# Down-projection weights loaded as two neighbouring rows per partition, with matching activation transposes, in a mixture-of-experts layer

## The chip, the cores and the metric

The kernel runs on one core of one Trainium2 chip. The metric is the device time of one execution in microseconds. All data is float32. The weights are read from the chip's high-bandwidth memory (HBM) by 16 DMA engines into the on-chip memory of 128 partitions; TensorE (PE) multiplies, VectorE (DVE), ScalarE (ACT) and GpSimd (POOL) do the rest, and SyncE (SP) issues the transfers.

## The reference

One layer over 256 tokens of width 1024: a mixer (a state-space scan and a gated recurrence from one input projection), a cross-attention into 256 memory tokens, and a mixture of experts, each added to the stream, and a last norm. The change touches the mixture of experts alone. What it computes for the rows `xb` that were routed to expert `e`:

```python
gu = xb @ w_gate_up[e] + b_gate_up[e]              # 1024 x 2048
g_ = jnp.minimum(gu[..., ::2], SWIGLU_LIMIT)
u_ = jnp.clip(gu[..., 1::2], -SWIGLU_LIMIT, SWIGLU_LIMIT)
act = (u_ + 1.0) * (g_ * jax.nn.sigmoid(SWIGLU_ALPHA * g_))
return act @ w_down[e] + b_down[e]                 # 1024 x 1024
```

Each token goes to 4 of 32 experts, and its four results are summed with the gates' weights.

## The kernel before

The first 400 us or so do the mixer and the attention. Then the 32 experts are done two at a time, in 16 pairs; pairs 2 to 15 are one loop on every engine. Each expert has 64 slots for tokens, so the two experts of a pair fill the two halves of TensorE's 128 columns.

**Weights.** A pair needs 24 chunks of 1 MiB: numbers 0 to 7 are the gate and up weights of its first expert, 8 to 15 those of its second, 16 to 23 the down weights of both in turn. A gate-and-up chunk is 128 rows of the matrix, one row of 8 KB to each partition. A down chunk is 256 rows of 4 KB. Before the change partition `p` takes rows `p` and `128 + p` of them, so two runs of 4 KB. All go into a ring of 12 slots of 1 MiB in the on-chip memory (`ring`; in the first pairs four dead tiles serve as further slots). `refill` on SP issues the chunks in the order of their use: ahead of each it waits until TensorE is done with the chunk that held the slot (`used`, which waits on `chunk_used`), then `expert_chunk` issues it. Behind chunk 0 of a pair SP also waits until TensorE has read the biases of the pair before, and loads four rows of biases (`load_biases`).

**TensorE in a pair** (`experts` in the tensor block): the bias of the first expert (L1083), its gate-and-up product over 8 chunks (L1096), the same for the second expert, with the weighted sum of the pair before in its middle (L1072); then `turn_act` for the first expert (four transposes of its 128 x 512 activations, L1112), two transposes of gates (L1129), the gather of the next pair's tokens (`gather`, L1065), `turn_act` for the second expert, the biases of the down product (L1141), and the down product over 8 chunks (L1154). Ahead of each chunk PE waits for its landing (`pair_landed`).

**The order of the down product's inner dimension.** The 1024 activations of a token stand in two halves of 512, one in each half of the partitions of `act_sb`. A transpose takes 128 of the 512 columns and puts them on the 128 partitions, to match one set of 128 rows of the down weights:

```python
f = 2 * c + kk
...
last = pe.matmul(pair_ps[0][SLOTS * b:SLOTS * (b + 1), n * BANK:(n + 1) * BANK],
                 actT[:, b, f % 4, SLOTS * (f // 4):SLOTS * (f // 4 + 1)],
                 weights(p, chunk + b)[:, at:at + BANK], start=False, stop=(f == 7),
                 skip_group_check=True)
```

Which 128 columns a transpose takes must be the same 128 rows that the chunk's part `kk` holds, partition by partition.

Of the kernel before, what the change touches and what calls it, by code (L numbers as in the profile page):

```python
# [12 lines left out]
P = 128  # L13
# [66 lines left out]
def hybrid_trunk_kernel(nc, x, mem, norm_mix, w_in, ssd_conv_w, ssd_conv_b, ssd_dt_bias, ssd_a_log, ssd_d,  # L80
# [3 lines left out]
    with ExitStack() as ctx:  # L84
        def sb(name, shape, dt=F32):
            return ctx.enter_context(nc.sbuf_tensor(name, shape, dt))
# [25 lines left out]
        ident = sb("ident", [P, P])  # L112
# [68 lines left out]
        act_sb = scratch[:, 3328:4352].rearrange("p (b c) -> p b c", b=2)  # L181
# [11 lines left out]
        pair_ps = [misc[:, 2 * n:2 * n + 2, :].rearrange("p b n -> p (b n)") for n in range(2)]  # L193

        def misc_bank(name):
            return misc[:, MISC_AT[name] % 4, :]
# [91 lines left out]
        w_in_v, w_kv_v, w_q_v, w_o_v = (w[0].rearrange("(k p) n -> p k n", p=P) for w in (w_in, w_kv, w_q, w_o))  # L288
        w_out_v = w_out[0].rearrange("(h k p) n -> h p k n", h=2, p=P)
        up_v = w_gate_up[0].rearrange("e (k p) n -> e k p n", p=P)  # L290
        down_v = w_down[0].rearrange("e (c k p) n -> e c p k n", k=2, p=P)

        block = ctx.enter_context(nc.Block())

# [2 lines left out]
        def _(sp_):  # L297
# [41 lines left out]
            def expert_chunk(experts, n, dst, landed):  # L339

                if n < 2 * UP_CHUNKS:
                    e, c = experts[n // UP_CHUNKS], n % UP_CHUNKS
                    src = up_v[bass.ds(e, 1), c].rearrange("e p n -> p (e n)")
                else:
                    e, c = experts[n % 2], (n - 2 * UP_CHUNKS) // 2
                    dst = dst.rearrange("p (k n) -> p k n", k=2)
                    src = down_v[bass.ds(e, 1), c].rearrange("e p k n -> p (e k) n")
                sp_.dma_start(dst, src).then_inc(landed, 16)

            def ring_chunk(experts, n):  # L350
                expert_chunk(experts, n, ring[:, slot_of(n), :], ring_landed[slot_of(n)])
# [13 lines left out]
            for n in range(3):  # L365
                expert_chunk((0, 1), RING + n, extra[n], extra_landed[n])
# [4 lines left out]
            for n in range(DENSE_RING, 8):  # L371
                ring_chunk((0, 1), n)
            sp_.wait_ge(misc_filled, MISC_AT["norm3_0"] + 1)
            expert_chunk((0, 1), RING + 3, extra[3], extra_landed[3])
            sp_.wait_ge(misc_filled, MISC_AT["logits"] + 1)
            load_biases((0, 1))
# [382 lines left out]
        def _(pe):  # L759
# [82 lines left out]
            for s in range(WIDE):  # L842
                in_chunk(0, s)
                if s == 0:
# [3 lines left out]
                    for k in range(KT):  # L848
                        for n, (a, w) in enumerate(((aT_hi, w_dt_hi), (aT_lo, w_dt_hi), (aT_hi, w_dt_lo))):
                            last = pe.matmul(misc_bank("dtT")[0:HEADS, 0:S], w[:, k, :], a[:, k, :],  # L850
                                             start=(k == 0 and n == 0), stop=(k == KT - 1 and n == 2))
                    last.then_inc(misc_filled, 1)
                if s == 1:
                    wait_misc_free(pe, "dt")
                    pe.wait_ge(misc_freed["dve"], frees("dve", "dtT"))
                    for t in range(T):
                        last = pe.transpose(misc_bank("dt")[:, t * HEADS:(t + 1) * HEADS], dtT[:, t * P:(t + 1) * P],
                                            ident[0:HEADS, 0:HEADS])
# [15 lines left out]
            for j in range(KT):  # L874
                wait_misc_free(pe, f"lru{j}")
                bank = misc_bank(f"lru{j}")
                for w in range(2):
                    last = pe.matmul(bank[:, w * S:(w + 1) * S], bd[:, w, j, :], xr[:, j, :], start=True, stop=True)
# [17 lines left out]
            for t in range(T):  # L896
                for half in range(2):
                    name = f"xdt{2 * t + half}"
                    wait_misc_free(pe, name)
                    for j in range(4):  # L900
                        last = pe.transpose(misc_bank(name)[:, j * P:(j + 1) * P],
                                            xsT[:, 4 * half + j, t * P:(t + 1) * P], ident[:, :])
# [37 lines left out]
            for q in range(KV_CHUNKS):  # L940
                c = KV0 + q
# [11 lines left out]
            for n in range(2):  # L953
# [3 lines left out]
                for g in range(2):  # L957
                    for j in range(2):
                        last = pe.matmul(misc_bank(name)[:, g * S:(g + 1) * S], ones, xsT[:, 4 * n + 2 * g + j, :],
                                         start=(j == 0), stop=(j == 1))  # L960
# [82 lines left out]
            for t in range(T):  # L1043
                for k in range(KT):
                    last = pe.matmul(misc_bank("logits")[:, t * EXPERTS:(t + 1) * EXPERTS], xT[:, k, t * P:(t + 1) * P],
                                     wr[:, k, :], start=(k == 0), stop=(k == KT - 1))
# [8 lines left out]
            for t in range(T):  # L1055
                last = pe.matmul(bank[0:EXPERTS, 2 * EXPERTS:2 * EXPERTS + 1], sel[:, t, :], ones[:, 0:1],
                                 start=(t == 0), stop=(t == 1))
# [50 lines left out]

            def turn_act(p, b):
                pe.wait_ge(act_made, p * 2 + b + 1)  # L1110
                for j in range(4):
                    last = pe.transpose(pair_ps[0][:, j * P:(j + 1) * P], act_sb[:, b, j * P:(j + 1) * P], ident[:, :])  # L1112
                last.then_inc(act_turned, 1)

            def experts(p):
# [8 lines left out]

                pe.wait_ge(gu_freed, p * 2 + 1)
                turn_act(p, 0)
                pe.wait_ge(pick_gate_made, p + 1)
                for t in range(T):
# [3 lines left out]
                gather(p + 1)  # L1132
                pe.wait_ge(actT_made, p * 2 + 1)
                turn_act(p, 1)

                pe.wait_ge(actT_made, p * 2 + 2)
# [33 lines left out]
            for t in range(T):  # L1170
                pe.transpose(turned[0:EXPERTS, t * P:(t + 1) * P], rank_tab[:, t, 0:EXPERTS], ident[:, :])
                last = pe.transpose(turned[0:EXPERTS, S + t * P:S + (t + 1) * P], gate_tab[:, t, 0:EXPERTS], ident[:, :])
# [481 lines left out]
```

## Time and profile before

| | us |
|---|---|
| time, median of 3 runs | 1391.98 |
| the three runs | 1391.52, 1391.98, 1395.8 |
| span of the profiled execution, first to last instruction | 1390.1 |
| PE busy in it | 1281.2 (92%) |
| DVE, ACT, POOL busy | 388.6, 242.3, 232.3 |

The profiled execution's own time is its span of 1390.1 us; 1.9 us lie between it and the median of the runs. A busy PE is a PE that has a matmul in its pipeline, at whichever clock was granted to it; it does not say that the matmul ran at full speed.

### The profile page before, as it was taken

To read this page: it belongs to the slowest core of one execution; us is meant where nothing else is said; L and a number is where in the kernel's file an instruction comes from. 1 tells how busy PE (TensorE), PEld (TensorE's weight loads), DVE (VectorE), ACT (ScalarE), POOL (GpSimd) and SP (SyncE) were. 2 spreads that over 40 slices of the span, in tenths; PEclk is the share of its full clock that TensorE was granted. 3 is DMA by queue.
4 is the path that set the end of the run, shared out by engine and by line. 5 is a ranking of instruction groups with operands and counts; after the bars stand their busy time and mean duration, and the time that the engine had idled before them with its cause. 6 is when DMAs were issued, how large, how long until landed. Compare 5 with 4: busy or idle time off the path is not lost.

```text
span 1390.1 us, 17525 instructions
## 1 busy us (share of the span) xinstructions
PE 1281.2 (92%) x6854; PEld 671.6 (48%) x6854; DVE 388.6 (28%) x688; ACT 242.3 (17%) x370; POOL 232.3 (17%) x113
## 2 busy tenths in 40 slices
PE   6889778999989999999999999999999999999997
PEld 6888768898953332333323243332333334332333
DVE  2929996532332111111102111110211011111102
ACT  4475344345320000000000000000000000000001
POOL 6558545585400000000000000000000000000000
PEclk9999999999989899999999999998999989999999
DMA  6534423353869789899999999999999999999994
GB/s 202 170 104 146 127 91 122 122 182 122 329 262 415 272 361 421 349 417 380 416 420 413 423 376 420 417 416 421 410 424 415 418 418 415 420 414 422 416 418 166
DMA packets 120919, 454.30 MB, mean 327 GB/s; under 512 B 8712, under 2 KB 53968, under 8 KB 88080
## 3 DMA queue, kind: packets, MB, share of 16 engines
q1 hardware_dynamic: 118720, 451.40, 81.9%
q0 software_dynamic: 416, 1.20, 0.3%
q10 hardware_dynamic: 1744, 1.14, 0.3%
q8 instruction: 29, 0.48, 0.1%
q14 instruction: 10, 0.08, 0.0%
HBM read 452.66 MB, written 1.05 MB: 326 GB/s over the span
## 4 chain that ended last, share of the span: by engine, by line
PE 77%; DVE 14%; DMA 4%; ACT 3%; issue 3%; DVEq 0%; SPq 0%; ACTq 0%
PE misc L1096 31%; PE misc L1154 17%; PE wide L820 5%; PE misc L1065 5%; DVE xbc L1310 5%; PE misc L1083 4%; PE wide L794 4%; DMA ring<-in_w_gate_up_dram 4%; PE wide L1072 4%; PE misc L1141 2%; DVE kT L1346 2%; DVE scratch L1398 1%; PE wide L806 1%; DVE scratch L1568 1%; DVE scratch L1553 1%
## 5 line engine op out<-in xcount | busy, mean ns | idle before, releaser
L1096 PE MATMUL misc<-ring,scratch 128*64 128x512 f32 x1984 | 453.4, 613 | 1.2 <-DMA ring<-in_w_gate_up_dram 0.9
L1096 PEld LDWEIGHTS misc<-ring,scratch 128*64 128x64 f32 x1984 | 141.2, 141 | 312.4 <-issue 304.1
L456 POOL TENSOR_TENSOR w_lo<-ring,w_hi 128x1024 fp32r<-128x1024 f32 x88 | 223.2, 2554 | 139.5 <-ACT w_hi L545 139.5
L1154 PE MATMUL misc<-ring,scratch 128*64 128x512 f32 x1024 | 236.8, 623 | 0.0
L1552 DVE TENSOR_SCALAR scratch<-misc 128x512 f32<-128x512 f32 x32 | 22.1, 692 | 530.8 <-PE misc L1096 530.8
L1154 PEld LDWEIGHTS misc<-ring,scratch 128*64 128x64 f32 x1024 | 75.2, 143 | 160.5 <-issue 160.5
L545 ACT ACTIVATE w_hi<-ring 128x1024 fp32r<-128x1024 f32 x88 | 92.1, 1053 | 107.2 <-PE wide L794 51.5
L794 PE MATMUL wide<-aT_hi,w_hi 128*128 128x256 f32 x384 | 82.0, 296 | 18.7 <-ACT w_hi L545 18.2
L1568 DVE COPY scratch<-misc 128x512 f32<-128x512 f32 x16 | 11.1, 691 | 251.3 <-PE misc L1154 251.3
L794 PE MATMUL wide<-aT_lo,w_hi 128*128 128x256 f32 x384 | 80.1, 292 | 0.0
L1083 PE MATMUL misc<-kT,mask 1*64 1x512 f32 x256 | 65.8, 632 | 14.6 <-DVE scratch L1568 14.1
L1065 PE MATMUL misc<-scratch,xn 128*128 128x128 f32 x544 | 66.9, 283 | 12.6 <-DVE scratch L1553 10.4
L794 PEld LDWEIGHTS wide<-aT_hi,w_hi 128*128 128x128 f32 x384 | 63.0, 201 | 20.8 <-issue 15.3
L1065 PEld LDWEIGHTS misc<-scratch,xn 128*128 128x128 f32 x544 | 63.8, 196 | 16.5 <-issue 12.5
L1310 DVE SCALAR_TENSOR_TENSOR xbc<-scratch,par,xbc 128x256 f32<-128x256 f32 x72 | 65.1, 944 | 1.3
L726 ACT ACTIVATE scratch<-scratch 128x512 f32<-128x512 f32 x16 | 10.1, 630 | 304.9 <-DVE scratch L1552 304.9
L794 PEld LDWEIGHTS wide<-aT_lo,w_hi 128*128 128x128 f32 x384 | 63.0, 202 | 0.0
L728 ACT ACTIVATE scratch<-misc 128x512 f32<-128x512 f32 x16 | 9.6, 597 | 296.9 <-PE misc L1112 296.9
L794 PE MATMUL wide<-aT_hi,w_lo 128*128 128x256 f32 x384 | 55.6, 288 | 5.9 <-POOL w_lo L456 5.9
L1072 PE MATMUL wide<-scratch 128*128 128x512 f32 x128 | 59.2, 605 | 0.9 <-DVE scratch L1568 0.9
L738 ACT ACTIVATE scratch<-misc 128x512 f32<-128x512 f32 x16 | 9.6, 597 | 268.6 <-PE misc L1154 268.6
L794 PEld LDWEIGHTS wide<-aT_hi,w_lo 128*128 128x128 f32 x384 | 50.5, 195 | 7.6 <-POOL w_lo L456 7.6
(275 smaller groups left out, 1054.8 us busy)
## 6 DMA issues: line engine op xcount, KB each, us to landing
ring<-in_w_gate_up_dram SPq DMA_DIRECT2D x248, 1024.0 KB, 15.3
ring<-in_w_down_dram SPq DMA_DIRECT2D x128, 1024.0 KB, 18.6
ring<-in_w_in_dram SPq DMA_DIRECT2D x20, 1024.0 KB, 5.3
ring<-in_w_kv_dram SPq DMA_DIRECT2D x8, 1024.0 KB, 5.3
ring<-in_w_out_dram SPq DMA_DIRECT2D x8, 1024.0 KB, 5.0
ring<-in_w_q_dram SPq DMA_DIRECT2D x4, 1024.0 KB, 5.0
ring<-in_w_o_dram SPq DMA_DIRECT2D x4, 1024.0 KB, 5.0
xbc<-in_w_gate_up_dram SPq DMA_DIRECT2D x4, 1024.0 KB, 12.6
```

The costliest lines, as they stand in the source:

```text
L456: pool.tensor_tensor(w_lo[:, n % UNITS, :, :], slot_view(slot)[:, KH * half:KH * (half + 1), :], w_hi[:, n % UNITS, :, :], ALU.subtract).t ...
L545: act.activation(w_hi[:, u % UNITS, :, :], slot_view(c % DENSE_RING)[:, KH * half:KH * (half + 1), :], ACT.Copy)\
L794: last = pe.matmul(wide[:, c % WIDE, j * S:(j + 1) * S], w[:, j * P:(j + 1) * P], acts[:, k, :], start=(first and k == 0 and j == 0), stop ...
L820: last = pe.matmul(wide[:, 2 * t + n // 2, at:at + CHUNK_COLS], acts[:, k, t * P:(t + 1) * P], w, start=(first_half and n % 2 == 0 and fir ...
L1065: last = pe.matmul(pair_ps[1][:, k * P:(k + 1) * P], xn[:, t, k * P:(k + 1) * P], pick[:, t, :], start=(t == 0), stop=(t == T - 1))
L1072: last = pe.matmul(wide[:, 2 * t + half, :], put[:, t * P:(t + 1) * P], y_sb[:, half * BANK:(half + 1) * BANK], start=False, stop=False, s ...
L1083: pe.matmul(ps[SLOTS * half:SLOTS * (half + 1), n * BANK:(n + 1) * BANK], ones[32 * b:32 * b + 1, 0:SLOTS], bias_up[32 * b:32 * b + 1, at: ...
L1096: last = pe.matmul(ps[SLOTS * half:SLOTS * (half + 1), n * BANK:(n + 1) * BANK], xsel[:, k, SLOTS * b:SLOTS * (b + 1)], weights(p, chunk)[ ...
L1141: last = pe.matmul(pair_ps[0][SLOTS * b:SLOTS * (b + 1), n * BANK:(n + 1) * BANK], ones[32 * b:32 * b + 1, 0:SLOTS], bias_down[32 * b:32 * ...
L1154: last = pe.matmul(pair_ps[0][SLOTS * b:SLOTS * (b + 1), n * BANK:(n + 1) * BANK], actT[:, b, f % 4, SLOTS * (f // 4):SLOTS * (f // 4 + 1) ...
L1310: last = dve.scalar_tensor_tensor(out=o, in0=src, scalar=par[:, col:col + 1], in1=o, op0=ALU.mult, op1=ALU.add)
L1346: last = dve.tensor_tensor_scan(rb[:, j, :], ab[:, j, :], ib[:, j, :], 0.0, ALU.mult, ALU.add)
```

## The change

The view of the down weights from which the chunks are cut, and the columns that the transposes take, are changed together. Partition `p` of a down chunk now takes rows `2p` and `2p + 1` of its 256, which are neighbours in memory, so one run of 8 KB. Part `kk` of the chunk then holds the rows of one parity, and `turn_act` takes every second column of a block of 256. The sum over the inner dimension is the same in another order.

```diff
-        down_v = w_down[0].rearrange("e (c k p) n -> e c p k n", k=2, p=P)
+        down_v = w_down[0].rearrange("e (c p k) n -> e c p (k n)", k=2, p=P)
...
                     e, c = experts[n % 2], (n - 2 * UP_CHUNKS) // 2
-                    dst = dst.rearrange("p (k n) -> p k n", k=2)
-                    src = down_v[bass.ds(e, 1), c].rearrange("e p k n -> p (e k) n")
+                    src = down_v[bass.ds(e, 1), c].rearrange("e p n -> p (e n)")
                 sp_.dma_start(dst, src).then_inc(landed, 16)
...
             def turn_act(p, b):
                 pe.wait_ge(act_made, p * 2 + b + 1)
+                turns = act_sb[:, b, :].rearrange("s (c p k) -> s c k p", k=2, p=P)
                 for j in range(4):
-                    last = pe.transpose(pair_ps[0][:, j * P:(j + 1) * P], act_sb[:, b, j * P:(j + 1) * P], ident[:, :])
+                    last = pe.transpose(pair_ps[0][:, j * P:(j + 1) * P], turns[:, j // 2, j % 2, :], ident[:, :])
                 last.then_inc(act_turned, 1)
```

No engine's order of instructions changes; only the shape of the 128 down transfers does. On SP, in the queue of the first pairs, the chunks of pair 0 and pair 1 stood so before (a row names the line, the tile that is filled, the tensor it comes from and the shape; `v`, `xbc` and `h` are the dead tiles):

```order
L348 DMA ring<-in_w_gate_up_dram 128x2048 x4
L348 DMA ring<-in_w_down_dram 128x2x1024 x8
L348 DMA v<-in_w_gate_up_dram 128x2048
L348 DMA xbc<-in_w_gate_up_dram 128x2048 x2
L348 DMA h<-in_w_gate_up_dram 128x2048
```

and so they stand now:

```order
L347 DMA ring<-in_w_gate_up_dram 128x2048 x4
L347 DMA ring<-in_w_down_dram 128x2048 x8
L347 DMA v<-in_w_gate_up_dram 128x2048
L347 DMA xbc<-in_w_gate_up_dram 128x2048 x2
L347 DMA h<-in_w_gate_up_dram 128x2048
```

Nothing moved; a down chunk has become a transfer of the same shape as a gate-and-up chunk, and all lines behind it are numbered one lower. The rows of `turn_act` on PE (four matmuls of 128 x 128 at L1112, now at L1112 as well, since a line was added ahead of them) read alike before and after: the step between the columns does not show in them.

## Rows read from the trace of the kernel before

**Rows 1.** The page, part 2: what the DMA engines moved, 40 slices.

```profile
GB/s 202 170 104 146 127 91 122 122 182 122 329 262 415 272 361 421 349 417 380 416 420 413 423 376 420 417 416 421 410 424 415 418 418 415 420 414 422 416 418 166
```

**Rows 2.** Windows, one for each of four pairs: length, engines' busy time, clock, DMA.

```profile
core 0: us, PE busy (x) PEld busy (x) DVE busy (x) ACT busy (x) POOL busy (x), PEclk, DMA share, GB/s
...
839.58:898.17 58.59, 56.24 (x269) 20.97 (x270) 8.81 (x18) 3.21 (x6) 0.00 (x0) 1.00 1.02 418
898.17:958.89 60.72, 58.37 (x269) 21.34 (x270) 8.80 (x18) 3.21 (x6) 0.00 (x0) 0.96 1.02 417
958.89:1020.39 61.50, 59.15 (x268) 21.55 (x270) 8.81 (x18) 3.21 (x6) 0.00 (x0) 0.95 1.01 416
...
1259.79:1321.26 61.47, 58.43 (x269) 20.99 (x270) 8.80 (x18) 3.21 (x6) 0.00 (x0) 0.97 1.02 418
```

**Rows 3.** Waits of PE from 420 to 1255 us: total, times, longest.

```profile
engine line waited for: us in total, times, longest us
...
PE misc L1141 <- ACT scratch L735: 9.6, 14, 0.7
PE misc L1065 <- DVE scratch L1553: 9.1, 14, 0.7
```

**Rows 4.** The same view from 1255 us to the end.

```profile
PE misc L1096 <- DMA ring<-in_w_gate_up_dram: 0.9, 2, 0.6
```

**Rows 5.** Waits of SP's queue over the span.

```profile
SPq L348 <- PE misc L1096: 281.1, 158, 14.2
```

**Rows 6.** Line L348, chunk 0 of two pairs, six pairs apart: issue, time to landing.

```profile
L348 SPq DMA_DIRECT2D ring<-in_w_gate_up_dram x1: 3262/3262/3262, 929.4 to 929.4; - x1
DMA to landing us min/median/max: 18.9/18.9/18.9
...
L348 SPq DMA_DIRECT2D ring<-in_w_gate_up_dram x1: 4637/4637/4637, 1295.2 to 1295.2; - x1
DMA to landing us min/median/max: 20.3/20.3/20.3
```

**Rows 7.** Windows in which only gate-and-up chunks, or only down chunks, land.

```profile
953.00:985.00 32.00, 31.00 (x118) 9.32 (x116) 4.02 (x9) 1.23 (x2) 0.00 (x0) 0.89 1.01 421
988.00:1004.00 16.00, 14.65 (x88) 7.51 (x86) 4.79 (x9) 1.99 (x4) 0.00 (x0) 1.00 1.03 410
1049.00:1066.00 17.00, 15.65 (x92) 7.84 (x90) 4.79 (x9) 1.99 (x4) 0.00 (x0) 1.00 1.03 412
```

**Rows 8.** PE's timeline over the last three pairs: start, us, line, operation.

```profile
start us, us, engine line op out<-in xcount [idle before <-releaser]
...
1201.13 13.95 PE L1096 MATMUL misc<-ring,scratch 128*64 128x512 f32 x64
1215.02 1.93 PE L1083 MATMUL misc<-kT,mask 1*64 1x512 f32 x8
...
1224.10 10.52 PE L1096 MATMUL misc<-ring,scratch 128*64 128x512 f32 x48
...
1242.90 13.95 PE L1154 MATMUL misc<-ring,scratch 128*64 128x512 f32 x64
...
1259.72 12.33 PE L1096 MATMUL misc<-ring,scratch 128*64 128x512 f32 x56
...
1274.48 1.93 PE L1083 MATMUL misc<-kT,mask 1*64 1x512 f32 x8
...
1283.56 10.88 PE L1096 MATMUL misc<-ring,scratch 128*64 128x512 f32 x48
...
1302.73 15.59 PE L1154 MATMUL misc<-ring,scratch 128*64 128x512 f32 x64
...
1321.19 12.24 PE L1096 MATMUL misc<-ring,scratch 128*64 128x512 f32 x56
...
1335.67 1.93 PE L1083 MATMUL misc<-kT,mask 1*64 1x512 f32 x8
...
1344.75 10.88 PE L1096 MATMUL misc<-ring,scratch 128*64 128x512 f32 x48
```

**Rows 9.** Lines L1112, L1552 and L1568: duration in ns, min/median/max.

```profile
L1112 PEld LDWEIGHTS misc<-ident,scratch x128: 138/141/146, 438.2 to 1361.0; 128*128 128x128 f32 x128
...
L1552 DVE TENSOR_SCALAR scratch<-misc x32: 691/692/692, 422.6 to 1355.7; 128x512 f32<-128x512 f32 x32
...
L1568 DVE COPY scratch<-misc x16: 691/691/692, 460.6 to 1379.6; 128x512 f32<-128x512 f32 x16
```

## The prediction, made before the changed kernel was run

> **What bounds the kernel now.** The change touches only the expert stage, from about 400 us to the end, so I read that stage, DMA first. The page's row of GB/s shows the DMA engines running at 410 to 424 GB/s in every slice from the 25th to the last but one [rows 1]. That looks like a kernel bound by its transfers, and a faster transfer would then be worth its full size. The windows by pair tell another story. A pair on PE takes 58.59 us where the granted clock is 1.00 (2.4 GHz) throughout, and 60.72 or 61.50 us where it is 0.96 or 0.95 in the mean; the three add up to 180.81 us, and in each of them PE stands idle for the same 2.35 us (length minus busy) [rows 2]. So what makes one pair longer than another is not waiting but stretches at the lower of the clock's two levels (1.2 GHz). The view of waits confirms it: up to 1255 us PE's waits of some weight in the loop are those on ScalarE and VectorE, 0.7 us once a pair each [rows 3], and no wait on a transfer of weights is among them. Only behind 1255 us, in the last two pairs, does PE wait for a gate-and-up chunk [rows 4]. And SP's queue waits for PE to free a slot, 281.1 us over the span at L1096 alone [rows 5]: through most of the stage the ring is what is full.
>
> Two rates that nearly agree explain this. Chunk 0 of one pair was issued at 929.4 us and landed 18.9 us later, at 948.3; that of the pair six later landed at 1295.2 + 20.3 = 1315.5 [rows 6]. That is (1315.5 - 948.3) / 6 = 61.2 us for the transfers of a pair, against 180.81 / 3 = 60.3 us for a pair on PE. The transfers started ahead and lose about 0.9 us of their lead with each pair. The lead is used up just as the kernel ends.
>
> How much PE loses by that is read from its timeline [rows 8]. The first expert's product, from its start to the next bias, takes 1215.02 - 1201.13 = 13.89 us where nothing is late. In the last two pairs it takes 1274.48 - 1259.72 = 14.76 and 1335.67 - 1321.19 = 14.48, so 0.87 and 0.59 us more. The second piece of the other expert's product takes 10.52 us undisturbed and 10.88 in each of the last two pairs, 0.36 more each time. Together 0.87 + 0.59 + 0.36 + 0.36 = 2.18 us is all that PE waits for weights.
>
> **The change part by part.** *The transfers.* The 128 down chunks keep their bytes and their place in the queue; each is now one run of 8 KB per partition, the shape in which gate-and-up chunks already move in this kernel, so their rows are the price. Where only gate-and-up chunks land, the engines move 421 GB/s; where only down chunks land, 410 and 412 [rows 7]. Eight down chunks are 8.39 MB: 8.39 / 0.411 = 20.4 us before, 8.39 / 0.421 = 19.9 us after, 0.5 us less per pair. The transfers of a pair then need about 60.7 us instead of 61.2, and the lead shrinks by 0.4 us a pair, not by 0.9. Over the eleven pairs from the fifth on, in which the engines run at full rate, the lead at the end is some 5 us larger than before. The late chunks were late by 0.9 us at most, so they are in time.
>
> What follows for PE is bounded from two sides. If only the waits go, the gain is the whole 2.18 us. But without the waits PE reaches each place at another time, and the clock falls elsewhere. The round of three pairs of 58.59, 60.72 and 61.50 us [rows 2] comes a second time; a third round begins with the pair at 1201.13 us [rows 8] and is broken by the waits. Unbroken, the last pair but one would take 60.72 instead of 61.47 us, 0.75 less; the last one would start with 61.50 - 58.59 = 2.9 us lost to the clock, but would save its waits of 0.95 and the slow down product, which I take at 15.59 - 13.95 = 1.6 us from the pair before it [rows 8], a net loss of 0.3. So the other end is a gain of about 0.5 us. I take a value between them, 1 us.
>
> By the Trainium skill (DMA: Bandwidth & Descriptors, Specifications) transfers run at line rate from 512 bytes on; both run lengths lie far above that, so by the rule nothing is saved in the queue and the sum is 0. The trace does not agree with it in this range: 410 to 412 against 421 GB/s [rows 7].
>
> *The transposes.* Eight of 128 x 128 per pair now load their stationary operand from every second column, a step of 8 bytes in each partition. No operand of PE is read so in the trace of before. The nearest rows are VectorE's: L1552 reads every second float of a PSUM tile of 128 x 512 in 692 ns, L1568 a contiguous one in 691 [rows 9]. Nothing by that row. The bound above is that each load takes twice its 141 ns [rows 9]: 4 x 0.141 = 0.56 us more for each `turn_act`. That of the first expert lies under PE's wait of 0.65 us (9.1 / 14) for VectorE ahead of the gather [rows 3]. That of the second has no cover: ScalarE's copy waits for it, and PE at L1141 waits for the copy; 16 x 0.56 = 9 us. Below nothing is excluded, since the same columns are read in the same number. I take 0, as the one row of that step size shows, and keep 9 us for the range. If the first one's cover were gone it would cost another 9 us; nothing in the change takes it away.
>
> *SP's queue.* The instructions and waits are the same in number and order; chunk 0 of the next pair, the bias loads and the 15 chunks behind them are issued when PE frees slots, as before. If PE is on time, they are issued up to 2 us earlier at the end, which nobody waits for.
>
> **The sum.** Against the profiled execution, 1390.1 - 1 = 1389.1 us; with the 1.9 us that lie between its span and the median of the runs, 1391.0. A measurement of this kernel can tell about 0.3% from no change, 4.2 us, which is also the spread of the three runs before. So the forecast is that no change will be seen.
>
> **The rivals.** *The transfers are the bound after all.* If PE's 60.3 us a pair were itself set by the landing of chunks in a way that the waits do not show, all 16 pairs would gain 0.45 to 0.5 us: 1391.98 - 16 x 0.45 = 1384.8. For it speaks the row of GB/s, and that the two periods lie within 1 us. Against it stands the pair of 58.59 us (25.17 MB in that time would be 430 GB/s, more than any slice shows), and that no wait on weights shows before 1255 us. Chance 0.13.
>
> *The strided loads cost time.* Each second `turn_act` then delays ScalarE's copy and the down product, up to 16 x 0.56 = 9 us, so up to 1400. It decides the sign beyond 0.3% from (4.2 + 1) / 16 = 0.33 us a turn on, loads of some 220 ns instead of 141. For it speaks that no row of PE shows such a step; against it VectorE's two rows. Chance 0.09.
>
> *The change does nothing for the queue*, because the 2.5% between the windows of rows 7 comes from something else than the length of the runs (the down chunks land while the bias loads and the gather run, for one). Then 1392. Chance 0.08.
>
> *The clock falls in another pattern.* A fall costs about 1.6 us a time, and the pairs differ by 0 to 2.9 us through it alone [rows 2]. If a small shift at the stage's start puts PE in another round, three falls more or less make 5 us either way, 1387 to 1396. For it speaks the run of 1395.8 among the three; against it that nothing ahead of 1255 us should shift. Chance 0.1, both ways alike.
>
> **How the numbers follow.** The forecast has 0.6: 1389.5 to 1392, 1391.0 its value. Slower than 1396.2 are two thirds of the strided case (0.06) and 0.04 of the clock's; faster than 1387.8 are the bound case (0.13) and 0.04 of the clock's; the rest, 0.73, is within 0.3%. The range goes down to 1384, which takes in the bound case, and up to 1397, which takes in a clock that falls three times more and a strided load at half its bound (1391 + 4.5 = 1395.5); it leaves out a load at its full bound.
>
> **What the profile would show.** The windows in which down chunks land at 420 GB/s or more (first step); no wait of PE on a gate-and-up chunk behind 1255 us, and first products of 13.9 us in the last pairs, or longer ones only at a clock of 0.5 (second step); L1112's loads at 141 ns (third step); pairs of 58.6 us wherever the clock is at 1.00, so that the product's time is unchanged. The prediction is wrong if pairs at full clock are shorter than 58.6 us, if loads at L1112 are well above 200 ns, or if the number of falls of the clock from 470 to 1255 us differs.

## The result: slower by 0.4%

| | before | changed |
|---|---|---|
| median of 20 runs, us | 1391.85 | 1400.3 |
| lowest to highest | 1384.46 to 1396.3 | 1379.99 to 1404.34 |
| span of the profiled execution | 1390.1 | 1398.3 |
| mean granted clock in it | 0.960 | 0.952 |

The ratio of the changed kernel to the one before is 1.0041, with a 95% interval of 1.0021 to 1.0061; the two medians over all 20 runs differ by 8.45 us, 0.6%. The ratios in this document leave out runs more than 1.5% above the fastest of the same kernel; some kernels below have two groups of runs some 20 us apart, so their medians over all runs are given too. The forecast was 1391.0 us and no change that can be seen; the time lies above its range, 1384 to 1397.

**The transfers did what was forecast.** In windows of the changed kernel in which only gate-and-up chunks land (first row) and only down chunks land (the others), the engines now move the same:

```profile
1014.00:1046.00 32.00, 31.00 (x139) 9.79 (x136) 4.01 (x9) 1.23 (x2) 0.00 (x0) 1.00 1.01 424
...
992.00:1008.00 16.00, 14.74 (x88) 7.84 (x86) 4.79 (x9) 1.98 (x4) 0.00 (x0) 1.00 1.02 422
1052.00:1068.00 16.00, 14.74 (x88) 7.67 (x84) 4.79 (x9) 1.99 (x4) 0.00 (x0) 1.00 1.01 422
```

Down chunks went from 410 and 412 GB/s [rows 7] to 422. The waits of PE behind 1255 us, in the same view as [rows 4], hold no transfer any more:

```profile
PE misc L1082 <- DVE scratch L1568: 2.1, 2, 1.0
PE misc L1141 <- ACT scratch L734: 1.4, 2, 0.7
PE misc L1064 <- DVE scratch L1553: 1.1, 2, 0.6
```

**The loads of the transposes did not.** Line L1112 of the changed kernel, duration in ns min/median/max, against 138/141/146 in [rows 9]:

```profile
L1112 PEld LDWEIGHTS misc<-ident,scratch x128: 195/208/219, 439.5 to 1370.9; 128*128 128x128 f32 x128
```

A load of every second column takes 208 ns instead of 141. Directly that costs little. The first turn lies under PE's wait ahead of the gather, which is 1.1 us for two pairs now where it was 0.65 us for one; the four matmuls of a second turn take 0.64 us in PE's timeline against 0.60. The windows by pair of the changed kernel, as in [rows 2], tell how little, and where the time went instead (length, busy times, then the granted clock, the DMA's share and GB/s):

```profile
844.51:903.18 58.67, 56.36 (x269) 21.14 (x270) 8.80 (x18) 3.21 (x6) 0.00 (x0) 1.00 1.01 422
903.18:964.15 60.97, 58.71 (x269) 21.54 (x269) 8.80 (x18) 3.21 (x6) 0.00 (x0) 0.96 1.01 422
964.15:1025.47 61.32, 59.06 (x269) 21.72 (x270) 8.80 (x18) 3.21 (x6) 0.00 (x0) 0.96 0.98 408
1025.47:1085.87 60.40, 58.14 (x268) 21.55 (x270) 8.80 (x18) 3.21 (x6) 0.00 (x0) 0.97 1.01 422
1085.87:1148.36 62.49, 60.23 (x268) 21.83 (x270) 8.80 (x18) 3.21 (x6) 0.00 (x0) 0.94 1.00 414
1148.36:1209.73 61.37, 59.10 (x268) 21.70 (x270) 8.80 (x18) 3.21 (x6) 0.00 (x0) 0.96 0.95 396
```

A pair at full clock takes 58.67 us instead of 58.59. Sixteen times 0.08 is 1.3 us, and 8 are to be explained. The rest is the clock. (A *fall* is a stretch at the lower level; a *round* is three pairs that follow each other.) In the kernel before, the three pairs that follow those of [rows 2] repeat their round; these are its windows:

```profile
1020.39:1078.98 58.59, 56.24 (x269) 20.97 (x270) 8.80 (x18) 3.21 (x6) 0.00 (x0) 1.00 1.02 418
1078.98:1139.60 60.62, 58.27 (x269) 21.35 (x269) 8.80 (x18) 3.21 (x6) 0.00 (x0) 0.97 1.02 417
1139.60:1201.20 61.60, 59.25 (x269) 21.58 (x270) 8.80 (x18) 3.21 (x6) 0.00 (x0) 0.95 1.02 417
```

One pair in three runs at 1.00 there, and the round takes 180.81 us. In the changed kernel one round is like that (180.96 us), and the next has no pair at 1.00: 60.40, 62.49 and 61.37 us, 184.26 together. That is 3.4 us more in one round. Another such piece is the very first pair: its down product falls to the lower level, 16.85 us instead of 13.94 (the chain of the changed kernel, then of the one before):

```profile
448.30 16.85 PE misc L1154 x64
```

```profile
446.60 13.94 PE misc L1154 x64
```

The products of the first pair started 1.2 us later (409.91 against 408.68 us in the two chains), those of the second 4.6 us (474.08 against 469.47), those of the pair at 844.51 4.9 us, those at 1209.73 8.5 us, and the spans differ by 8.2. So the loss came in two steps of 3.4 and 3.6 us, each with a fall of the clock that the other kernel did not have there, on top of 1.2 us from ahead of the stage, which the change does not touch. These are two single executions, and neither step alone is a mark of the change. The profiled run of g2 below, a kernel as fast as the one before, has the fall in the first pair too (its down product takes 16.80 us), and the kernel before has rounds without a pair at 1.00 as well, as that of 184.15 us from 655.43 to 839.58 us. What differs is how many such rounds there are; the experiments have to show where they come from.

### The profile page after: what moved, and what is told of

The parts are those of the page before. It is cut to its first block, busy times and chain, and to the rows that moved or that the text cites. A ratio compares the mean times of both kernels' runs of the same rounds, so it can differ in the third digit from the quotient of the medians.

```text
span 1398.3 us, 17525 instructions
## 1 busy us (share of the span) xinstructions
PE 1292.5 (92%) x6854; PEld 678.4 (49%) x6854; DVE 387.8 (28%) x688; ACT 242.4 (17%) x370; POOL 232.4 (17%) x113
## 4 chain that ended last, share of the span: by engine, by line
PE 81%; DVE 14%; ACT 3%; issue 2%; DMA 0%; DVEq 0%; ACTq 0%
PE misc L1095 33%; PE misc L1154 17%; PE wide L819 5%; PE misc L1064 5%; PE misc L1082 5%; DVE xbc L1310 5%; PE wide L793 4%; PE wide L1071 4%; PE misc L1141 2%; DVE kT L1346 2%; DVE scratch L1398 1%; PE wide L805 1%; DVE scratch L1568 1%; DVE scratch L1553 1%; ACT scratch L734 1%
## 5 line engine op out<-in xcount | busy, mean ns | idle before, releaser
L1552 DVE TENSOR_SCALAR scratch<-misc 128x512 f32<-128x512 f32 x32 | 22.1, 691 | 533.8 <-PE misc L1095 533.8
L1568 DVE COPY scratch<-misc 128x512 f32<-128x512 f32 x16 | 11.1, 692 | 255.3 <-PE misc L1154 255.3
```

## The experiments

Two theories. *Strided loads*: the transposes' loads, 208 ns instead of 141, are what makes the kernel slower, by way of the clock. Rival, *transfers*: chunks that land earlier, and at other moments, shift PE and its clock. A second question lies under the first: do the loads bring the clock down because PE multiplies less while it loads, or because they make a pair 0.03 to 0.08 us longer?

### Each part alone, and the order made elsewhere

e1 keeps the new transfers and takes the transposes back; e2 the reverse:

```diff
 # e1: the changed kernel, with
-pe.transpose(..., turns[:, j // 2, j % 2, :], ident[:, :])
+pe.transpose(..., act_sb[:, b, j * P:(j + 1) * P], ident[:, :])
 # e2: the kernel before, with
-pe.transpose(..., act_sb[:, b, j * P:(j + 1) * P], ident[:, :])
+pe.transpose(..., turns[:, j // 2, j % 2, :], ident[:, :])
```

> The down chunks are loaded with two neighbouring rows per partition, and the transposes take contiguous columns as before, so activations and rows of the weights do not belong together and the sums are other sums. If the strided loads of the transposes are what made the changed kernel slower: loads at L1112 back at 141 ns, pairs of 58.59 us at full clock, and a time like that before or up to 2 us less, 1390 to 1392. If the transfers are it (chunks that land earlier, at other moments): 1398 to 1402, as in the changed kernel.

> The transposes take every second column, and the down chunks are loaded in two runs of 4 KB as before (sums of other pairs, as in the run beside it). If the strided loads are the cause: loads at L1112 of 208 ns, and 1398 to 1402. If the transfers are: 1390 to 1393, with the loads at 208 ns all the same.

e1: 1390.55 us, ratio 0.9989 (0.9972 to 1.0006). e2: 1398.9 us, ratio 1.0046 (1.0028 to 1.0064), with loads of 209 ns and pairs of 58.62 to 58.67 us at full clock. Both came out as the theory of the strided loads said: with them alone the whole loss is there, and the transfers alone cost nothing that can be seen. (The trace of e2 is that of its fastest run, 1383.84 us; the other twelve lie at 1396.8 to 1402.7. More on it below.)

e3 does the whole computation with the new transfers, and lets VectorE put the columns in order as it reads them out of PSUM (the memory into which TensorE writes its results), so that the transposes load contiguous columns:

```diff
-halves = pair_ps[b].rearrange("p (f w) -> p w f", w=2)
+halves = pair_ps[b].rearrange("p (c q k w) -> p w c k q", c=2, k=2, w=2)
+g_out, u_out = (x.rearrange("p (c k q) -> p c k q", c=2, k=2) for x in (g_sb, u_sb))
```

> The whole computation, with two neighbouring rows per partition: VectorE puts the columns in the order of the weights when it reads the gate-and-up product out of PSUM (a step of 16 bytes instead of 8 there), so that the transposes load contiguous columns. If the strided loads are the cause: L1112 at 141 ns, L1552 at 692 ns, 1390 to 1392. If the transfers are the cause: 1398 to 1402. If the larger step costs VectorE time ahead of the gather: L1552 and L1553 above 692 ns, and 16 times the difference more.

1390.34 us, ratio 0.9978 (0.9959 to 0.9997). Lines L1111 (the transposes) and L1552 (VectorE's read, now with a step of 16 bytes in PSUM), ns min/median/max:

```profile
L1111 PEld LDWEIGHTS misc<-ident,scratch x128: 138/141/146, 440.7 to 1360.3; 128*128 128x128 f32 x128
```

```profile
L1552 DVE TENSOR_SCALAR scratch<-misc x32: 691/692/693, 425.1 to 1355.0; 128x512 f32<-128x512 f32 x32
```

The larger step costs VectorE nothing, the loads are back at 141 ns, and the kernel is faster than the changed one and a little faster than the one before.

### Length without strided loads, first try

e4 is the kernel before with one transpose of the second turn done twice:

```diff
+if b == 1:
+    last = pe.transpose(pair_ps[0][:, 3 * P:4 * P], act_sb[:, b, 3 * P:4 * P], ident[:, :])
```

> The kernel before, with the last of the four transposes of the second turn done twice, so that a pair is longer by about 0.1 us without any strided load. If a small lengthening of a pair is enough to bring the clock down in more pairs: 1398 to 1403, with more stretches at half clock than before. If it takes the strided loads themselves (PE less busy while it loads): 16 x 0.1 = 1.7 us more than before, 1393 to 1394.

1394.66 us, ratio 1.0008 (0.9987 to 1.0028); a pair at full clock took 58.69 us. Five of its 12 runs lie at 1388 to 1389.5 and seven at 1393.5 to 1398. The median lies just above the range of the second case, 1393 to 1394, and below that of the first, so taken alone it speaks against length. The runs that follow show that 0.04 us is enough; why 0.10 us does less is not shown.

### One turn at a time

f1 makes the first expert's turn strided (with its down weights in runs of 8 KB), f2 the second's; the other expert is as before. Both do the whole computation.

```diff
+if n % 2 == 0:      # f2: == 1
+    src = near_v[bass.ds(e, 1), c].rearrange("e p n -> p (e n)")
+else:
+    dst = dst.rearrange("p (k n) -> p k n", k=2)
+    src = down_v[bass.ds(e, 1), c].rearrange("e p k n -> p (e k) n")
```

> The whole computation. The first expert of a pair has its down weights in runs of 8 KB and its turn strided; the second expert is as before. The first turn lies under PE's wait for VectorE ahead of the gather. If a pair only suffers where its length grows, this one should be as before or a little faster: 1389 to 1393. If it is the time in which PE loads and does not multiply that brings the clock down, wherever it lies, part of the 8 us should stand: 1394 to 1400.

> The whole computation, with the second expert's turn strided and its down weights in runs of 8 KB; the first expert is as before. The second turn has no cover. If what counts is the length of a pair (0.04 to 0.08 us more): 1397 to 1401. If it is loading without multiplying, in both turns alike: about half of the 8 us, 1394 to 1398.

f1: 1389.43 us, ratio 0.9972 (0.9952 to 0.9991), pairs of 58.59 us at full clock. f2: four runs at 1380.5 to 1381.0 and three at 1402.1 to 1403.1, with pairs of 58.62 us. f1 came out as length would have it; f2 as neither of its forecasts said. So strided loads under the wait do no harm; those that lengthen the pair split the runs into two groups, one above the kernel before and one below it. The profiled run of f2 is one of those at 1402: three rounds of three pairs after each other at 184.3 us,

```profile
659.97:844.22 184.25, 177.20 (x800) 64.83 (x802) 26.41 (x54) 9.64 (x18) 0.00 (x0) 0.95 1.00 410
844.22:1028.53 184.31, 177.21 (x801) 64.84 (x802) 26.41 (x54) 9.64 (x18) 0.00 (x0) 0.95 1.00 410
1028.53:1212.79 184.26, 177.21 (x801) 64.84 (x802) 26.41 (x54) 9.64 (x18) 0.00 (x0) 0.95 0.99 410
```

### Length alone, both ways

The test that settles it leaves loads and transfers alone. ScalarE's copy behind the second turn is made 48 columns longer (g1, from e3) or shorter (g2, from the changed kernel), which takes 0.04 us:

```diff
 # g1
-act.activation(actT[:, 1, :, :].rearrange("p j c -> p (j c)"), pair_ps[0][:, 0:BANK], ACT.Copy)
+act.activation(scratch[:, 4864:4864 + BANK + 48], pair_ps[0][:, 0:BANK + 48], ACT.Copy)
 # g2: BANK - 48 in both places
```

> The whole computation with contiguous transposes and runs of 8 KB (as in e3), and ScalarE's copy behind the second turn 48 columns longer than it needs to be, about 0.04 us, so that a pair at full clock takes 58.63 us as with the strided loads. If the length of a pair decides how often the clock falls: more pairs with falls than in e3, and a median of 1396 to 1402, or two groups of runs near 1381 and 1402. If the strided loads themselves do it: as e3 plus 0.6, 1390 to 1392.

> The changed kernel, strided loads and all, with ScalarE's copy behind the second turn 48 columns shorter (those activations are left out and old ones stand in their place), about 0.04 us, so that a pair at full clock takes 58.59 us again. If the length of a pair decides: 1388 to 1392, with loads at L1112 still at 208 ns. If the strided loads themselves bring the clock down: 1397 to 1401.

g1: 1400.21 us over its 12 runs (seven at 1399.9 to 1405.3, five at 1380.9 to 1386.4), with contiguous loads. Its ratio is 0.9988 (0.9944 to 1.0032); what tells it from e3 is not a mean but its two groups, since no run of e3 or of the kernel before beside g1 lies above 1397. Its copy, its loads, and two of its rounds of three pairs:

```profile
L734 ACT ACTIVATE scratch<-misc x16: 637/637/637, 446.3 to 1376.2; 128x560 f32<-128x560 f32 x16
```

```profile
L1111 PEld LDWEIGHTS misc<-ident,scratch x128: 137/141/144, 440.5 to 1375.8; 128*128 128x128 f32 x128
```

```profile
842.76:1027.03 184.27, 177.09 (x800) 64.56 (x802) 26.41 (x54) 9.76 (x18) 0.00 (x0) 0.95 0.99 410
1027.03:1211.31 184.28, 177.10 (x801) 64.58 (x802) 26.41 (x54) 9.76 (x18) 0.00 (x0) 0.95 0.99 410
```

g2: 1390.01 us, ratio 0.9984 (0.9962 to 1.0007), with the strided loads in place:

```profile
L734 ACT ACTIVATE scratch<-misc x16: 557/557/557, 444.8 to 1361.7; 128x464 f32<-128x464 f32 x16
```

```profile
L1112 PEld LDWEIGHTS misc<-ident,scratch x128: 195/207/219, 438.9 to 1361.3; 128*128 128x128 f32 x128
```

```profile
840.35:898.93 58.58, 56.36 (x268) 21.14 (x270) 8.80 (x18) 3.17 (x6) 0.00 (x0) 1.00 1.01 422
...
840.35:1021.19 180.84, 174.12 (x800) 64.41 (x802) 26.41 (x54) 9.52 (x18) 0.00 (x0) 0.97 1.01 418
1021.19:1201.99 180.80, 174.12 (x801) 64.44 (x802) 26.40 (x54) 9.52 (x18) 0.00 (x0) 0.97 1.00 417
```

40 ns more in ScalarE's copy, and a kernel without any strided load runs at the changed kernel's times in seven of twelve runs; 40 ns less, and the changed kernel is as fast as the one before. The strided loads act through the length of the pair.

All runs together bear this out. Of the 69 runs of the six kernels whose pairs have 0.03 to 0.08 us more (changed, e2, f2, f3, g1, g4), 50 lie above 1397 us; of the 60 runs of e1, e3, f1, g2 and h2, none does, and of the 125 of the kernel before, one. The profiles agree. Behind the first pair the length of 14 pairs can be read in each; of these, four run at full clock in e1, e3, f1, g2 and h2, three in the kernel before, two in the changed kernel, f3 and g4, one in f2 and none in g1.

But the length moves the odds and does not fix the pattern. The profiled run of e2, its fastest, has loads of 209 ns and pairs of 58.62 us, and still four pairs at full clock and rounds as short as those of the kernel before:

```profile
527.91:708.82 180.91, 174.12 (x800) 64.41 (x802) 26.41 (x54) 9.64 (x18) 0.00 (x0) 0.97 0.99 404
708.82:889.83 181.01, 174.13 (x800) 64.42 (x802) 26.40 (x54) 9.64 (x18) 0.00 (x0) 0.97 1.02 417
```

h2 goes 40 ns further down, from e3:

> As e3 (contiguous transposes, runs of 8 KB), with ScalarE's copy behind the second turn 48 columns shorter, so a pair 0.04 us shorter than in the kernel before, 58.55 us at full clock (those activations are left out). If a shorter pair always means fewer falls: under 1389, towards 1381. If the time only follows whether rounds of three pairs come out at 180.8 us or longer, and 58.59 is already short enough: 1388 to 1392, as e3.

1388.77 us, ratio 0.9976 (0.9962 to 0.9991), pairs of 58.55 us: where the two cases meet, but close to e3 and 8 us from 1381. The time does not follow the length smoothly:

| pair at full clock, us | kernels | median of all runs, us |
|---|---|---|
| 58.55 | h2 | 1388.8 |
| 58.59 | before, e1, e3, f1, g2 | 1389.4 to 1393.3 |
| 58.62 to 58.67 | changed, e2, f3, g4; g1 by its copy | 1398.3 to 1400.3 |
| 58.62 | f2 | four at 1381, three at 1402 |
| 58.69 | e4 | 1394.7, in two groups |

### A larger step

g4 is the kernel before with transposes that take every fourth column.

> The kernel before with transposes that take every fourth column (other columns than the weights' rows, so other sums): the price of a larger step. If a load's time grows with the step: L1112 well above 208 ns, 300 or more, and a pair longer by 0.1 to 0.3 us. If any step costs the same: 208 ns, and a time as in e2, 1397 to 1401.

Line L1112 of g4, ns min/median/max; 1399.19 us in the median of 10 runs (four at 1384.5 to 1390.6, six at 1397.6 to 1404.3), ratio 1.0032 (0.9994 to 1.0071):

```profile
L1112 PEld LDWEIGHTS misc<-ident,scratch x128: 195/211/219, 436.9 to 1368.3; 128*128 128x128 f32 x128
```

A step of four costs what a step of two costs.

### Taking the idle places away

f3 adds two matmuls of 128 x 256 to the changed kernel where PE waits around the turns. f4 is e3 with the second expert's gate-and-up bias issued at the start of a pair, where PE waits 1.0 us. g3 is both together. h1 is g3 with the old transfers and the old order.

```diff
 # f3
+pe.matmul(pair_ps[0][:, BANK + S:2 * BANK], ident[:, :], mask3[:, 0:S], start=True, stop=True)
 # f4, in experts(p) of the tensor block
+pe.wait_ge(xsel_made, p + 1)
+up_bias(p, 1)
...
-up_bias(p, 1)
 gate_up(p, 1)
```

> The changed kernel with one matmul of 128 x 256 added ahead of the two transposes of gates and one behind the second turn, each of 0.45 us, where PE otherwise waits for VectorE and ScalarE; their results go to a part of PSUM that is written over before it is read. If the clock falls because PE does too little around the turns, there are fewer stretches at half clock and the time is 1360 to 1385, below both kernels, although PE has more to do. If the falls come only from where a pair lies in time, the time is 1396 to 1405.

> The whole computation: the columns put in order by VectorE, runs of 8 KB, contiguous transposes, and the bias of the second expert's gate-and-up product issued at the start of a pair, where PE otherwise waits 1.0 us for the copies out of PSUM. A pair at full clock takes 57.6 instead of 58.6 us. If only that 1.0 us counts: 1390 - 16 = 1374. If the idle time also brought the clock down, less than that, until the transfers (60.6 us a pair) hold PE: 1365 to 1375, with waits on gate-and-up chunks. If these waits bring the clock down in their turn: 1376 to 1388.

> The whole computation: f4 with the two added matmuls of f3, so that none of PE's three idle places in a pair is left as it was. If idle time around the turns is what brings the clock down: no or few falls, pairs held by the transfers, 1365 to 1380. If the falls follow the length of a pair, or the gather with its short matmuls is enough for them: 1385 to 1395.

> The whole computation as in g3 (no idle place of PE left as it was), but with the down weights in two runs of 4 KB and the columns in their old order. In g3 the transfers hold PE from about 770 us on, ten pairs. If the longer runs are worth 0.5 to 0.6 us a pair wherever the transfers are the bound: g3 plus 5 to 8 us, 1384 to 1387. If the difference between the rates comes from something else than the length of the runs: as g3, 1379 to 1380.

f3 came out as its second case said: 1398.31 us (seven runs, one at 1380.3 and six at 1396.6 to 1403.7; ratio 0.9999, 0.9949 to 1.0049). Fuller idle places around the turns do not by themselves keep the clock up. f4 came out in none of its cases: 1390.94 us, ratio 0.998 (0.9957 to 1.0002). It removed 1.0 us of waiting from each pair and got nothing for it; the clock falls in every pair, and three pairs take as long as the bad round above:

```profile
829.21:890.65 61.44, 60.09 (x268) 21.83 (x270) 8.80 (x18) 3.21 (x6) 0.00 (x0) 0.92 0.99 411
890.65:952.10 61.45, 60.10 (x269) 21.84 (x270) 8.80 (x18) 3.21 (x6) 0.00 (x0) 0.92 0.99 410
952.10:1013.53 61.43, 60.08 (x268) 21.81 (x270) 8.80 (x18) 3.21 (x6) 0.00 (x0) 0.92 0.99 411
```

g3 is the fastest: 1379.33 us, ratio 0.9915 (0.9883 to 0.9948), its six runs within 1.3 us. That is in the range which its first case gave, idle time as the cause, but what that case named did not follow: the clock still falls, 0.960 in the mean as in the kernel before. Here PE does wait for the transfers, and its pairs are uneven because of that:

```profile
PE misc L1095 <- DMA ring<-in_w_gate_up_dram: 16.6, 30, 0.6
```

```profile
882.00:944.32 62.32, 60.21 (x273) 21.96 (x274) 8.80 (x18) 3.32 (x6) 0.00 (x0) 0.95 1.01 422
944.32:1003.26 58.94, 56.80 (x273) 21.17 (x274) 8.80 (x18) 3.32 (x6) 0.00 (x0) 1.00 1.01 422
1003.26:1063.93 60.67, 57.34 (x273) 20.99 (x274) 8.80 (x18) 3.33 (x6) 0.00 (x0) 1.00 1.01 422
```

h1: 1383.69 us, ratio 0.9929 (0.9917 to 0.9942), 4 us above g3 by the medians, where 5 to 8 were expected. The interval of its ratio lies within that of g3, so the ratios do not tell the two apart. Nor are the 4 us the transfers' alone: from 1004.88 to 1250.80 us PE of h1 does not wait for a transfer at all, and its clock is 0.92 there, as in f4, although its idle places are filled as in g3. What the traces do show is the queue's part: over the nine pairs from 757 us on, chunk 0 of a pair landed every 61.2 us in h1 and every 60.6 us in g3.

## Why the prediction was wrong

**What bounds the kernel: right.** PE at its granted clock, not the transfers; e1, with the faster transfers alone, gained no more than its interval (0.9972 to 1.0006). One reading of the waits was short: the largest row in the view of [rows 3] is another, PE's wait of 1.0 us for VectorE at the start of a pair. It is not on a transfer, so the conclusion stands; it is the wait that f4 takes away.

```profile
PE misc L1083 <- DVE scratch L1568: 12.0, 12, 1.0
```

**The transfers: right.** 410 and 412 GB/s became 422; the 2.5% do come from the length of the runs, whatever else differs: from the landing of the last gate-and-up chunk of a pair to that of its last down chunk it is 20.5 us in the traces of the kernel before, e2 and h1, and 19.9 us in those of the changed kernel, e1, e3 and g3. The rule of the Trainium skill (DMA: Bandwidth & Descriptors, Specifications) by which 512 bytes are enough for line rate does not hold between 4 and 8 KB here.

**The waits at the end: right.** They are gone, and the gain of 0.5 to 2 us for them is of the order of what e1 and e3 show (2.7 and 3.0 us below the median of the kernel before beside them, 1393.29), though it can't be told from noise in e1, and part of it can be the clock's: their profiles have four pairs at full clock behind the first, that of the kernel before has three.

**The transposes: the step that failed.** The prediction took 0, "as the one row of that step size shows". That row was VectorE's, and it read PSUM; TensorE's loads read the other on-chip memory (SBUF), and took 208 ns instead of 141. The row of another engine out of another memory was no price for them. By the Trainium skill (SBUF — State Buffer, Door 1: the DMA port swizzle) reads with at least two hits in each line of 16 bytes go at full rate, which a step of two floats has; the loads do not bear that out, nor do they get slower at four floats, with one hit a line (g4).

**The price of a slower load: the second half of the failure.** The prediction priced it per turn, up to 0.56 us, and set the point from which the sign is decided at 0.33 us a turn. The second turn grew by some 0.04 us and the kernel still lost 8. The sum had no term for what a few hundredths of a us do to the clock, and nearly all of the 8 us lay there. The rival that named another pattern of the clock had 0.1, both ways alike, and was argued down because "nothing ahead of 1255 us should shift": it is what happened, started by the loads of the other rival. Two of the signs that the prediction named for being wrong came in: loads above 200 ns, and another number of falls.

**What would have given it away.** The round of 58.59, 60.72 and 61.50 us that comes twice in exactly 180.81 us was in the windows, and the prediction used it. That a round repeats to the hundredth suggests that the falls keep step with the pairs, so that a change of a pair's length in the tensor stream can move them; I used it only for the last two pairs. It would have told of the risk, not of the size: 0.10 us more in e4 cost less than 0.04 in g1.

## What to carry to other kernels

Where pairs at full clock and slower pairs follow each other in a regular round, price a small change of the loop's length by what it does to the round, with both signs, before pricing its own microseconds; a change that is hidden under another engine's wait (f1) is harmless there, one that is not (f2) can cost or gain some 10 us against the kernel before, and 20 from run to run. When a layout needs reordering, do it where an engine reads with a step for nothing, as VectorE did out of PSUM (e3), not in TensorE's load. Look at all runs of a kernel: a median over two groups 20 us apart, as in g1, describes neither.

## What the runs showed of the hardware

A load of 128 x 128 floats for a transpose takes 141 ns from contiguous columns, 208 from every second and 211 from every fourth. VectorE's read out of PSUM takes 692 ns at steps of 8 and of 16 bytes and 691 contiguous. Transfers of 1 MiB moved 410 to 412 GB/s in runs of 4 KB and 422 in runs of 8 KB. ScalarE's copy of 512 columns, 597 ns in the changed kernel, is 40 ns longer or shorter with 48 columns more or less.

The granted clock fell to its lower level in two of three pairs in most rounds of the kernels with pairs of 58.59 us, and in all three in many rounds of those with pairs of 58.62 us and more. In a round of the kernel before, the fall comes in the down product, behind the turns, the gather and the two waits between them (15.65 us from 939.87 us on, against 13.95 at full clock), and again at the start of the next pair, behind PE's wait of 1.0 us. What decides in a single run of g1 or f2 which of the two groups it joins was not found: the profiled runs of both are of the group at 1402, and only e2's trace, of another kernel, shows what a run of the lower group looks like. Why 0.10 us more does less than 0.04 stays open too. That less idle time does not by itself raise the clock is shown by f3 and f4. Why g3, which fills the same places, escapes may be that its pairs wait for transfers and so lose step; h1 speaks for it, whose clock is 0.92 just where it does not wait for them, but it was not tested by itself.
